# A pooling mixer turned round (projection before norm and window means) and two RWKV blocks made one

## The edit

Pooling. The means run over tokens and the projection over channels, so their order can be turned; 1/rms is one number per token and so moves behind the projection too. `pool_project` multiplies X times the norm's gain (split as for an MLP) by the group weights, with the tokens as output rows; `pool_head` scales these rows by 1/rms where they leave PSUM, and multiplies them by a constant band matrix (windows, counts, minus h) per group, which also turns them back to channel rows. The 16 multiplies, the window sums and the count table go. There is no pooling block any more: input, MLP and pooling head share blocks, history, weights and band are loaded earlier, and at the end of the third MLP half of the next pooling stage's input is split and projected. The rows for output come from X times a diagonal matrix of gains.

RWKV. The first two blocks are one: head sums, norm, scans, spread and scaling stand between and inside the k and v projections, and bonus, gate and the last operands at their end.

```diff
     def finish_act(act, stage, end):
...
+            square_tiles(act, range(HALF), S["pool_sq"] if after[stage].startswith("pool") else None)
+        if after[stage].startswith("pool"):
+            pool_weights_hi(act)
...
+    def finish_pe(pe, stage):
+        if after[stage].startswith("pool"):
+            pe.wait_ge(S["residual"].sem, S["residual"].at(1))
+            pool_turn_history(pe)
...
+            pool_project(pe, 0, 0)
+            pool_project(pe, 0, 1)
     def finish_dve(dve, stage, end, half_used):
...
+        if after[stage].startswith("pool"):
+            pool_weights_lo(dve)
         make_lo(dve, end, early=True)
         add(1, end)
+    def pool_project(pe, pair, t):
+        for g in (2 * pair, 2 * pair + 1):
+            for k in range(2):
...
+                nc.tensor.matmul(out, hi, pool_w_r[:, c, :], start=k == 0, stop=False)
+                nc.tensor.matmul(out, hi, pool_w_rest[:, c, :], start=False, stop=False)
+                mm = nc.tensor.matmul(out, lo, pool_w_r[:, c, :], start=False, stop=k == 1)
+        mm.then_inc(S["pool_z"].sem, 1)
@@ pool_head, lists that stand ahead of the MLP's own
+        def act(act):
+            act.wait_ge(turned.sem, turned.at(1))
+            nc.scalar.activation(tail_r[:, :, DEC:LAST], turned_history(), ACT.Copy).then_inc(hist_hi.sem, 1)
+            split_hi(act, stage, left, pool_hi)
+            square_tiles(act, left, S["pool_sq"])
...
+            make_hi(act, a, early=True)
+            make_hi(act, a + 1, early=True)
+            act.wait_ge(rms.sem, rms.at(1))
...
+        def dve(dve):
...
+            make_lo(dve, a, early=True)
+            make_lo(dve, a + 1, early=True)
+            dve.wait_ge(sums.sem, sums.at(1))
+            dve_own.step(dve, nc.vector.tensor_scalar(var[:, 0:4], PS[:, 3, 0:4], 1.0 / D, EPS, ALU.mult, ALU.add))
...
+        def pe(pe):
...
+            pool_project(pe, 1, 0)
+            pool_project(pe, 1, 1)
+            pe.wait_ge(S["pool_added"].sem, S["pool_added"].at(2))
...
+            pool_project(pe, 0, 2)
+            pool_project(pe, 1, 2)
...
+            for c in range(C):
...
+                nc.tensor.matmul(PS[:, c, P:SEQ], mixed[:, 1, f], pool_band[:, g, P + HIST:2 * P + HIST],
+                                 start=True, stop=False)
+                nc.tensor.matmul(PS[:, c, 0:P], mixed[:, 0, f], pool_band[:, g, 0:P], start=False, stop=False)
+                nc.tensor.matmul(PS[:, c, P:P + HIST], mixed[:, 0, f], pool_band[:, g, P:P + HIST],
+                                 start=False, stop=False)
+                nc.tensor.matmul(PS[:, c, SEQ:T], mixed[0:LAST, 2, f], pool_band[0:LAST, g, 2 * P + HIST:BAND],
+                                 start=False, stop=True).then_inc(pooled.sem, 1)
     def stage_input():
+                if after["input"].startswith("pool"):
+                    pool_loads(sp, 0)
+                    pool_load_band(sp)
+                first_loads(sp)
...
+                if after["input"].startswith("pool"):
+                    pool_weights_lo(dve)
                 dve.wait_ge(pe_s.sem, pe_s.at(C + 1))
                 nc.vector.tensor_copy(vecs[:, :], PS[:, 0, 0:NVEC * C]).then_inc(dve_s.sem, 1)
     # stage_rwkv: PE between k and v, and inside v
+                            if s == 1:
+                                pe.wait_ge(key_squares.sem, key_squares.at(2))
...
+                                    mm = nc.tensor.matmul(PS[0:HN, 0, 0:T], to_head[:, c, :], key_sq[:, c, :], start=c == 0,
+                                                          stop=c == C - 1)
-                            pe.wait_ge(lora_out.sem, lora_out.at(3 + g))
+                            pe.wait_ge(*((lora_out.sem, lora_out.at(4)), (key_scaled.sem, key_scaled.at(2)))[g])
...
+                            if p == 2 and g == 0:
...
+                                    mm = nc.tensor.matmul(PS[:, 4 + m, 0:T], from_head[0:HN, 4 * half + m, :], norm_inv,
+                                                          start=True, stop=True)
     # stage_rwkv: POOL
+                pool.wait_ge(bonus_parts.sem, bonus_parts.at(1))
+                pool.wait_ge(decays.sem, decays.at(2))
+                nc.gpsimd.tensor_tensor(k[:, :, :], k[:, :, :], shrunk[:, :, :], ALU.mult).then_inc(late_keys.sem, 1)
     # stage_rwkv: DVE
+                make_lo(dve, a0 + 9)
+                dve.wait_ge(summed.sem, summed.at(C))
+                V.tensor_tensor(logw[:, :, :], ar[:, 1, :, :], logw[:, :, :], ALU.subtract).then_inc(earlier.sem, 1)
+                scale_keys(0)
...
+                make_lo(dve, a0 + 10)
+                scale_keys(1)
+                dve.wait_ge(decays.sem, decays.at(1))
+                V.tensor_copy(last_decay[:, :, :],
...
+                step(V.scalar_tensor_tensor(ar[:, 0, :, :], t1[:, :, :], -1.0, logw[:, :, :], ALU.mult, ALU.mult))
                 make_lo(dve, a0 + 11)
```

More of the change, by code:

```diff
@@ L376, in build @@
     SPLIT["attn"] = ("ln1_g", 1, x_hi, x_lo)
+    for j in range(2):
+        SPLIT[f"pool{j}"] = ("ln1_g", 3 * j, x_hi, x_lo)
     after = dict(zip(STAGES, STAGES[1:]))
@@ L397, in square_tiles, with start_act @@
                 ins.then_inc(sig.sem, 1)
-    def start_act(act, stage, a):
-        split_hi(act, stage, range(HALF if half_split[stage] else 0, C), S["xhi_ready"])
+    def start_act(act, stage, a, ready=None):
+        split_hi(act, stage, range(HALF if half_split[stage] else 0, C), S["xhi_ready"], ready)
         make_hi(act, a)
@@ L424, in start_pool, with start_dve @@
             .then_inc(S["added"].sem, 1)
-    def start_dve(dve, stage, a):
-        split_lo(dve, stage, range(HALF if half_split[stage] else 0, C), S["xhi_ready"], S["xlo_ready"])
+    def start_dve(dve, stage, a, between=None):
+        split_lo(dve, stage, range(HALF if half_split[stage] else 0, C), S["xhi_ready"], S["xlo_ready"], between)
         make_lo(dve, a)
@@ L623, in _ @@
             def _(dve):
-                start_dve(dve, stage, a)
+                if head:
+                    head["dve"](dve)
+                start_dve(dve, stage, a, head and head["between"])
                 def lo(it, j):
@@ L692, in _ @@
                         mm.then_inc(chunk_used, 1)
+                finish_pe(pe, stage)
+        if head:
+            head["close"]()
         start_close(stage)
@@ L1689, in _ @@
                     ins.then_inc(lora_out.sem, 1)
+                sigmoids(0)
+                sigmoids(1)
                 make_hi(act, a0 + 9)
-                make_hi(act, a0 + 10)
-                act.wait_ge(proj_out.sem, proj_out.at(4))
-                act.wait_ge(in_lo.sem, in_lo.at(6))
-                for c in range(C):
-                    nc.scalar.activation(t2[:, c, :], k[:, c, :], ACT.Square, scale=vec("rwkv_k_k", 0, c))
+                sigmoids(2)
+                sigmoids(3)
@@ new lines, in _ @@
+                act.wait_ge(key_inverse.sem, key_inverse.at(1))
+                nc.scalar.activation(norm_inv, norm_inv, ACT.Sqrt).then_inc(key_root.sem, 1)
+                act.wait_ge(lora_out.sem, lora_out.at(4))
+                act.wait_ge(modulated.sem, modulated.at(1))
+                for c in range(C):
+                    ins = nc.scalar.activation(modulation[:, c, :], rate[:, c, :], ACT.Identity, bias=one_less[:, c:c + 1],
+                                               scale=vec("rwkv_k_a", 0, c))
```

626 lines of the change are left out of this document (345 added, 281 removed).

## What the kernel has to compute

```python
def pool_mixer(h, hist, n_hist, w, scale):   # h: normalised rows; hist: the 15 rows before (zeros for the prompt)
    xp = jnp.concatenate([hist.astype(h.dtype), h], axis=1)
    csum = jnp.concatenate([zeros, jnp.cumsum(xp, axis=1)], axis=1)
    for gi, win in enumerate((2, 4, 8, 16)):             # 4 groups of 256 channels
        cs = slice(gi * 256, (gi + 1) * 256)
        cnt = jnp.minimum(t + 1 + n_hist, win)           # trailing mean over at most win rows
        groups.append((hi[..., cs] - lo) / cnt)
    pooled = jnp.concatenate(groups, axis=-1) - h
    mixed = jnp.einsum('btgc,gcd->btgd', pooled.reshape(B, T, 4, 256), w)   # one 256x256 matrix a group
    return mixed.reshape(B, T, D) * scale, xp[:, -15:]   # the last 15 normalised rows are outputs too
```

```python
    kk = (k * k_k).reshape(B, T, H, N)
    kk = kk * lax.rsqrt(jnp.maximum(jnp.sum(kk * kk, axis=-1, keepdims=True), 1e-24))
    k = k * (1.0 + (a - 1.0) * k_a)
    bonus = (jnp.sum(r * k * r_k, axis=-1, keepdims=True) * v)     # ... and its output times the gate g
```

## Where the time went without the edit

| | |
|---|---|
| median of three runs | 1432.1 us |
| profiled execution, its span | 1435.61 us, 1433.7 us |
| PE busy | 1288.3 us, 90% of the span, 11080 products |
| weight loads of PE (overlap it) | 1224.9 us, 85% |
| DVE busy | 834.0 us, 58% |
| ACT busy | 505.9 us, 35% |
| POOL busy | 53.7 us, 4% |
| mean granted clock of PE | 0.937 of 2.4 GHz |

### Its profile

The page is one execution under the profiler, slowest core; times in us unless marked ns, Lnnn a source line. Parts: engine busy times, 40 slices in busy tenths (PEclk is TensorE's granted clock), DMA queues, the critical chain, the costliest instruction groups (busy, mean ns, idle before and its releaser), DMA issues. The chain is left out here.

```text
span 1433.7 us, 24897 instructions
## 1 busy us (share of the span) xinstructions
PE 1288.3 (90%) x11080; PEld 1224.9 (85%) x11080; DVE 834.0 (58%) x892; ACT 505.9 (35%) x535; POOL 53.7 (4%) x43
## 2 busy tenths in 40 slices
PE   4799999999799999959995688799999966999998
PEld 2699999976699999949884587699999965999998
DVE  4766633678656663368566763656663347666333
ACT  2443422533343342324353223243332324343332
POOL 0100000100010000000003100010000001000000
PEclk9899999998799999989996696899999988999998
DMA  5254544523034554542420000144544522454430
GB/s 189 65 172 152 174 161 163 173 87 99 30 118 157 166 171 153 176 147 89 138 89 21 11 2 6 43 149 152 171 165 159 176 91 62 147 175 152 171 118 34
DMA packets 98912, 174.67 MB, mean 122 GB/s; under 512 B 11700, under 2 KB 19020, under 8 KB 98822
## 3 DMA queue, kind: packets, MB, share of 16 engines
q1 hardware_dynamic: 98500, 173.22, 37.0%
q10 hardware_dynamic: 322, 0.10, 0.0%
HBM read 170.98 MB, written 2.33 MB: 121 GB/s over the span
## 5 line engine op out<-in xcount | busy, mean ns | idle before, releaser
L302 DVE TENSOR_TENSOR w_lo<-raw,w_hi 128x2048 fp32r<-128x2048 f32 (+1 forms) x104 | 238.0, 2288 | 311.7 <-ACT w_hi L288 311.4
L317 PE MATMUL PS<-mlp_x_hi,w_hi 128*128 128x288 f32 x1024 | 306.6, 299 | 12.3 <-DVE mlp_x_lo L390 7.1
L288 ACT ACTIVATE w_hi<-raw 128x2048 fp32r<-128x2048 f32 (+1 forms) x104 | 197.7, 1901 | 333.6 <-PE PS L319 331.7
L318 PE MATMUL PS<-mlp_x_hi,w_lo 128*128 128x288 f32 x1024 | 304.0, 297 | 0.0
L317 PE MATMUL PS<-ff_hi,w_hi 128*128 128x288 f32 x1024 | 303.4, 296 | 0.0
L319 PE MATMUL PS<-mlp_x_lo,w_hi 128*128 128x288 f32 x1024 | 303.0, 296 | 0.0
L318 PE MATMUL PS<-ff_hi,w_lo 128*128 128x288 f32 x1024 | 302.5, 295 | 0.0
L319 PE MATMUL PS<-ff_lo,w_hi 128*128 128x288 f32 x1024 | 301.5, 294 | 0.0
L317 PEld LDWEIGHTS PS<-mlp_x_hi,w_hi 128*128 128x128 f32 x1024 | 193.4, 189 | 15.2 <-issue 11.3
L319 PEld LDWEIGHTS PS<-mlp_x_lo,w_hi 128*128 128x128 f32 x1024 | 194.4, 190 | 0.0
L318 PEld LDWEIGHTS PS<-mlp_x_hi,w_lo 128*128 128x128 f32 x1024 | 193.7, 189 | 0.2
(11 more groups left out here) (433 smaller groups left out, 1464.3 us busy)
## 6 DMA issues: line engine op xcount, KB each, us to landing
raw<-in_w_up SPq DMA_DIRECT2D x64, 1024.0 KB, 5.4
raw<-in_w_down SPq DMA_DIRECT2D x64, 1024.0 KB, 5.0
raw<-in_attn_w_in SPq DMA_DIRECT2D x6, 1024.0 KB, 6.2
raw<-in_attn_w_out SPq DMA_DIRECT2D x4, 1024.0 KB, 5.3
raw<-in_rwkv_w_r SPq DMA_DIRECT2D x4, 1024.0 KB, 5.1
raw<-in_rwkv_w_k SPq DMA_DIRECT2D x4, 1024.0 KB, 5.6
raw<-in_rwkv_w_v SPq DMA_DIRECT2D x4, 1024.0 KB, 5.5
raw<-in_rwkv_w_o SPq DMA_DIRECT2D x4, 1024.0 KB, 5.0
```

The costliest lines, as they stand in the source:

```text
L288: nc.scalar.activation(w_hi[:, n % SPLITS, :, 0:width], raw[:, n % RAWS, :, 0:width], ACT.Copy) \
L302: nc.vector.tensor_tensor(w_lo[:, n % SPLITS, :, 0:width], raw[:, n % RAWS, :, 0:width], w_hi[:, n % SPLITS, :, 0:width].bitcast(F32), ALU ...
L317: nc.tensor.matmul(out, hi, rhs_hi(k), start=first and k == 0, stop=False)
L318: nc.tensor.matmul(out, lo, rhs_hi(k), start=False, stop=False)
```

## Expected

TensorE is busy 90% of the span, so gains come only where it isn't streaming weights. 1435.6 - 11.5 (first pooling) - 16.5 (second) - 12.3 (RWKV) = 1395.3; less 3.5, 1391.8; plus some 4, 1396 us, range 1380 to 1416.

## Timing with the edit

New time over old: 0.9728, so faster.

The changed kernel took 1392.67 us (median of 4 runs, 1392.42 to 1393.68) beside 1432.44 of the kernel before (4 runs): ratio 0.9728, 95% interval 0.9707 to 0.9749. The forecast was 1396, from 1380 to 1416. The profiled execution's span is 1391.9 us, 41.8 less than before.

What follows compares the result with a forecast made beforehand.

Steps and rivals of the forecast that it cites:

- late vectors: Rival for the first pooling: small loads share the engines with bulk, input block ends 8 us later; 1404 us, chance 0.06.
- The 2 us allowed for the clock: First pooling's head: 2 us added for some work at the low clock level, 27.1 to 29 us.
- the banded products' price: Pooling heads: 0.112 to 0.118 us an instruction, from a row of 96 columns; 7.2 to 7.6 us a head.
- This costs 2.7: Second pooling: the second residual addition, queued behind two remainders, ends at 1167.4 instead of 1164.74 us.
- the price: RWKV: the key part moves ahead of the third projection, which starts at 726.0 us, 6.7 later than the old 719.3.
- The 4 us added for heads without slack: Whole sum: every head was laid out with at most one wait at a time, so 1391.8 was raised to 1396 us.
- the 3.5 that it took off: Whole sum: the profiled execution of before took 3.5 us above the median of the runs, subtracted at the end.
- One port: Rival in RWKV and pooling heads: GpSimd products each cost VectorE 3.7 us through a shared port; 1405 us, chance 0.13.
- Low clock: Rival in the pooling heads: tail, rows and bands run at 1.2 GHz, 10 us more each; 1416 us, chance 0.08.
- The merged block did shorten: Denies the RWKV rival that the merged block does not shorten, VectorE's list staying nearly as long; 1408 us, chance 0.09.
- no low clock went on into the MLPs: Denies the rival that the low clock persists into the MLPs, 5 us more a chunk; 1446 us with six, chance 0.04.
- The prompt extreme: Whole kernel: the fast end of the forecast, 1375 us, left out of the range 1380 to 1416.

Runs made afterwards that it cites:

- e3: Changed kernel with VectorE's two weight remainders moved behind the copies of the scaled projections, in the first pooling head alone: 1384.23 us, ratio 0.9676.
- e8: Changed kernel without the banded products of 15 columns: 1395.28 us in one run, beside 1433.48.
- e11: The changed kernel as it is, run and profiled once more: 1390.56 us, ratio 0.9707.
- e5: Changed kernel with the second residual addition ahead of the group weights' remainder at the third MLP's end, first weight remainder left to the head: 1400.19 us, ratio 0.9776.
- e9: Changed kernel, second pooling: group weights split first, residual added right behind the last product, first weight remainder and TensorE's first half of projections in the head: 1396.37 us.
- e1: Changed kernel with RWKV's two blocks of before, so the pooling change alone: 1404.83 us, ratio 0.9808.
- e2: Kernel before with RWKV's merged block, pooling as before: 1419.52 us, ratio 0.9919.
- e4: Changed kernel with the first head's five additions of squares on VectorE instead of GpSimd: 1387.34 us, ratio 0.9682.
- e7: Changed kernel with RWKV's product of keys and decay on VectorE instead of GpSimd: 1390.94 us, ratio 0.9702.

## Looking back

### Why the prediction held

**First pooling, forecast 10.7 to the MLP, measured 8.1 (5.8 to 8.1 over six profiles of this head, so the first profile was the luckiest).** The input block's end was right (the vectors' copy at 17.27, none of the late vectors). The head was 2.6 us longer than laid out. Three terms were too small: the sums of squares come 1.6 later (VectorE lengthens GpSimd's additions by 3.8; e3), the tail at the low clock costs 1.6, and the bands take 8.85 us instead of 7.2. The 2 us allowed for the clock took back part. The step that failed in size is the banded products' price, from a row of 96 columns that has other neighbours: e8 shows that neither the columns nor the number of products alone gives it. The bands ran at the high clock throughout, and the MLP started without the 3.3 us at 0.50 of the earlier trace rows. That is worth 1.8 us, where the forecast had 0.8: the hundredth product behind its first comes 13.8 us later instead of 15.5, and the MLP's last product ends after 206.0 instead of 207.7. The attention behind it takes this back in the first profile, but not in e11 (from the first MLP's start to the second's 361.4 us before, 362.9 in the changed kernel, 359.7 in e11).

**Second pooling, forecast 15.8, measured 16.3.** The laying out held almost step by step, counted from the last product or the block's start: residual's addition at +4.0 (4.0 forecast), block at +4.2 (4.3), sums 10.1 into the head (9.9), rows done at 14.6 (14.6), MLP at 23.4 (23.8). Two of these agree by luck. The sums were to wait for GpSimd's additions; they waited for the second half of the projections, which at clock 0.50 ended 9.3 into the head, not 7.6. And the 2 us set aside for the clock went into the bands, which took 8.85 us at 1.00, not 7.2. What it had wrong is what the lateness costs. "This costs 2.7" was true only as long as TensorE's half of the projections, called hidden beside it, ended no later; it ended 0.3 us earlier, and e5 and e9 show that each holds the block.

**RWKV, forecast 12.3, measured 11.7.** The third projection started 14.6 us behind the second (14.8), the price. The stall between its halves was 2.2 (2.9). VectorE waited once for GpSimd's product, 3.6 us at the copy (5.06 forecast); in its second half the projection stalled 0.4, not 2.3, because TensorE was itself slow in between (clock 0.91 over the projection). It ended 51.0 us behind the second (49.8); the transposes came at 61.65 (60.8).

**The 4 us added for heads without slack** weren't needed in the sum, which stood at 1391.8. That it came so near the 1392.67 is in part luck: the touched places gave 2.7 less, the stretches beside them 4.8 more, above all 4.2 in the recurrence and 2.7 more than forecast behind the fourth MLP's start, less 2.6 ahead of RWKV. If the recurrence of before is what put its profile over the median, the forecast had that part, in the 3.5 that it took off. The loss ahead of RWKV is chance: the changed kernel has it in one of its two profiles. In the recurrence these two differ by 1.8; that the 4.2 gained there are no effect of the change is likely, as e1 and e2 have them too, but with one profile of before it isn't shown.

**Behind the fourth MLP's start, forecast 0.7, measured 3.4.** On this side (219.5 to 221.0 in all kernels with the new pooling, 222.7 and 222.8 with the old one), the gain goes with the pooling, and the traces tell what of it is the warm start. The first 3.3 us from 1208.2 of before are at 0.50 and hold 16 products, those from 1168.3 of the changed kernel are at 1.00 and hold 25. The hundredth product behind the first, again, comes 13.8 us later instead of 15.5, and the 1.8 stay up to the fifteen-hundredth (201.0 instead of 202.8); the forecast had 0.7. The other 1.6 of the 3.4 come behind that, where 10.2 us of before are at 0.50 and 6.8 of the changed kernel (10.1 in e11, which takes 220.5).

**The rivals.** One port: right as a mechanism (e3, e4, e7) but smaller than its 9: in the first head 4.6 us of path with the low clock that the wait brings, in RWKV 1.2. Low clock: it came, for projections and tail in the first head and projections in the second. The first head's projections stayed hidden behind GpSimd's additions, and the tail cost 1.6. The second's took 2.4 longer, of which 0.4 at most is on the path, as GpSimd's additions ended 0.4 us before the sums of squares began. The bands stayed at 1.00. The merged block did shorten; the vectors weren't late; no low clock went on into the MLPs. The prompt extreme, put at 1375, comes to 1379 from its own three ends (16, 21 and 16) and the 3.5; nothing else hangs on it.

### What to carry to other kernels

Where GpSimd sums for TensorE, look at what VectorE does in those microseconds: moving two VectorE operations that nobody waited for yet gave 4.6 us to the first MLP's start. A block that begins when every engine has ended the last has as many critical ends as engines; before the latest is taken away, look at what the swap does to the next one: e5 made TensorE's end 4.5 us later. And before a few us are credited to a change, compare stretches that share their code in several profiles: here they differ by 4 to 5.6 us.

### What was not expected of the hardware

- A VectorE copy of 72 elements a partition took 3.86 us beside a GpSimd product and 0.22 us without it (e7).
- Two VectorE remainders and five GpSimd additions, 4.48 and 5.46 us apart (e3), took 5.25 and 9.30 us side by side: nearly all of the loss fell on GpSimd here.
- In a chain of fp32 products that each load weights, 15 columns, 128 columns and 32 columns over 47 rows follow one another at 0.22 to 0.34 us, and leaving out one of four saves 0.13 of 1.11 us (e8).
- Stretches of unchanged code took 573.9 to 578.1 us, and 135.3 to 140.9, from one profile to another; of the changed kernel's two profiles the shorter one had the higher clock in both.
